# Down panels four chunks behind, the last two chunks apart, and a norm's second transposes inside the next panel

## The chip, the cores and the metric

The kernel runs on the eight cores of one Trainium2 chip, one program with different data per core and no exchange between them. The metric is the device time of the slowest core, in microseconds. The clock that the tables speak of is the one granted to TensorE (PE), as a share of 2.4 GHz: 1.0 or 0.5 (1.2 GHz).

## The reference, cut to what matters

One inference step of a two-layer decoder trunk, all in float32: 528 prompt tokens (16 learned ones and 512 of the prompt) and 8 sample tokens, model width 1024.

```python
def conv_ffn(h, ffn_state, w_in, conv_w, conv_b, w_down):
    up, gate = jnp.split(h @ w_in, 2, axis=-1)           # 1024 -> 2 x 2816
    ext = jnp.concatenate([ffn_state.astype(up.dtype), up], axis=1)
    a = dwconv_valid(ext, conv_w) + conv_b               # causal, width 3
    return (jax.nn.silu(a) * gate) @ w_down, ext[:, -(FFN_CONV_WIDTH - 1):]
...
for i in range(DEPTH):                                   # 2 layers
    h = rms_norm(x, norm_mix[i])
    m = retention(h) if i == 0 else short_conv(h)
    x = x + m
    h = rms_norm(x, norm_ffn[i])
    x = x + conv_ffn(h)
return rms_norm(x, norm_final)
```

The retention and short-convolution mixers, the states that are returned, and the sample tokens' part are left out here; the change doesn't touch them.

## The kernel before, in words

Each core owns 66 prompt tokens, six tokens of halo before them and one sample token: 73 rows. All weights stream through every core, in 228 panels of 128 x 1024 floats (512 KB), in the order in which PE uses them. SyncE (SP) issues the loads into a ring of 34 slots; a load waits until the panel that had the slot has been used.

**Splitting.** To multiply in full precision, each panel is split into two float32r parts. ScalarE (ACT) copies it to the high part (`hi(w)`, line 745), VectorE (DVE) subtracts that from the raw panel and writes the low part in place (`lo(w)`, line 1037). PE then multiplies three times per 512 columns, high by high, low by high, high by low (`three`, lines 452 to 454). There are nine slots for high parts, so `hi(w)` waits until panel w - 9 has been used. The order of `hi` and `lo` among the other work of ACT and DVE is written out by hand, and each engine runs its list strictly in that order.

**An FFN.** The hidden width is cut in 11 chunks (`CHUNKS`) of 256. Chunk i takes four input panels (up and gate side by side, into one PSUM bank) and, `LAG` chunks later, two down panels, which accumulate into banks 4 and 5. Between them a chunk passes this chain: ACT copies the bank to `UG` with the norm's factor (line 920, `evac`), PE transposes it (line 665, `transpose_ug`), ACT copies the up half and forms the first convolution term (lines 926 and 934, `up_copy`), DVE adds two terms (line 1262, `conv`), ACT applies silu (line 939), DVE multiplies by the gate (line 1268, `z_chunk`), ACT and DVE split the product (lines 943 and 1272, `z_hi_chunk` and `z_lo_chunk`). Iteration i of ACT and DVE handles `evac(i)` and the rest of the chain of chunk i - 1, and splits the panels nine places ahead. After the last input chunk PE has the remaining down panels: those of chunks 7 and 8, with the transposes of chunk 10 between the first two, and then `down_last`.

**`down_last`** takes the four panels of chunks 9 and 10 column half by column half: first the left 512 columns of all four, so that DVE can add that half to x while PE does the right 512. It waits for `z_lo` of each chunk.

**A norm.** DVE adds the left half to x (line 1227); PE transposes it in the middle of the right half of `down_last` (line 491, bank 6); DVE multiplies by the gain (line 1051), ACT and DVE split (lines 788 and 1056). Then the same for the right half, with the transposes into bank 7 at the head of `next_h`. The norm's factor itself comes later, as the scale of `evac`. Norms 1, 2 and 3 are the ones ahead of FFN 0, of the short convolution and of FFN 1 and run through `next_h`; norm 4 is the last.

**The end.** x is multiplied by the last gain in two halves; ACT scales the left half by the norm's factor (line 1026), DVE the right half (line 1379), and SP issues four stores of y (lines 435 to 439), two for each half, and waits for all stores.

Of the kernel before, what the change touches and what calls it, by code (L numbers as in the profile page):

```python
# [41 lines left out]
NT = 1 + HALO + SHARE  # L42
# [14 lines left out]
N_RET = 64  # L57
IN = 4
CHUNKS = JF // 2
LAG = 3  # L60
FFN_PANELS = (IN + 2) * CHUNKS
T_BANK = (7, 1, 0, 2, 3)
VB_BANK = (5, 6, 7, 4)
# [89 lines left out]
def build(nc, io):  # L153
# [8 lines left out]
    with ctx:  # L162
# [66 lines left out]
        with ExitStack() as s:  # L229
            XG = sb("x_gained", [P, D], F32, s)  # L230
# [19 lines left out]
        sent = sem("sent")  # L250
# [117 lines left out]
        @block.sync  # L368
        def _(sp):
            def wait_free(kind, n):  # L370

                release, at = RING[kind, n][2]
                if release == "x":
                    sp.wait_ge(lo_ready, x_place(at) + 1)
                if release == "w":
                    sp.wait_ge(panel_used, at + 1)
                if release == "features":
                    sp.wait_ge(panel_used, W_K + 2 * HEADS)
                if release == "keys":
                    sp.wait_ge(score_done, HEADS)  # L380
                    sp.wait_ge(kd_t, 1)
                    sp.wait_ge(ks_kept, 1)
                if release == "s":
                    sp.wait_ge(state_sent[at], 16)
                if release == "rest":
                    sp.wait_ge(panel_used, N_RET)
                    sp.wait_ge(sent, 16)

            def load(w):
                wait_free("w", w)  # L390
                src = io["w_ret"][w] if w < N_RET else io["w_all"][w - N_RET]
                sp.dma_start(raw(w), src).then_inc(raw_in[RING["w", w][0]], 16)

            def load_x(k):
                sp.dma_start(raw_x(k), io["x_feat"][k]).then_inc(raw_in[RING["x", k][0]], 16)

            def load_state(h):
                wait_free("s", h)
                sp.dma_start(state(h), io["states"][h]).then_inc(raw_in[RING["s", h][0]], 16)

            sp.dma_start(GF4[:], io["gain_cols"]).then_inc(gain_in, 16)
            load_x(0)
            load(0)
            for k in range(1, KD):
                load_x(k)
            load(1)
            sp.dma_start(COS[:], io["cos_all"]).then_inc(tab_in, 16)
            sp.dma_start(SIN[:], io["sin_all"]).then_inc(tab_in, 16)
            load(2)
            load(3)  # L410
            sp.dma_start(X[0:NQP, :], io["x_own"]).then_inc(own_in, 16)
            load(4)
            load(5)
            sp.dma_start(XTOK[:], io["x_tokens"]).then_inc(xtok_in, 16)
            sp.dma_start(CSO[0:NQP], io["cos_sin_own"]).then_inc(own_tab_in, 16)
            sp.dma_start(GAM[:], io["gammas"]).then_inc(own_tab_in, 16)
            sp.dma_start(KDEC[:], io["k_decay"]).then_inc(own_tab_in, 16)
            load(6)
            load(7)
            sp.dma_start(PR[0:NQP], io["mask"]).then_inc(mask_in, 16)  # L420
            sp.dma_start(CF[:], io["ffn_consts"]).then_inc(small_in, 16)
            sp.dma_start(CC[:], io["conv_consts"]).then_inc(conv_in, 16)
            for w in range(W_Q, W_O):
                load(w)
            for h in range(HEADS):
                load_state(h)
            for w in range(W_O, W_ALL):
                load(w)
                if RING["w", w][2] == ("w", W_FFN[1]):
                    sp.dma_start(GB[0:NQP, :], io["last_gain"].partition_broadcast(NQP)).then_inc(gb_in, 16)  # L430
            sp.wait_ge(gf_kept, 12)
            sp.dma_start(io["ffn_last"], GF[:]).then_inc(sent, 16)
            sp.dma_start(io["conv_last"], GC[:]).then_inc(sent, 16)
            sp.wait_ge(y_first, 1)
            sp.dma_start(io["y"][0:64, 0:512], XG[0:64, 0:512]).then_inc(sent, 16)
            sp.dma_start(io["y"][64:NT, 0:512], XG[64:NT, 0:512]).then_inc(sent, 16)
            sp.wait_ge(y_ready, 1)
            sp.dma_start(io["y"][0:64, 512:], XG[0:64, 512:]).then_inc(sent, 16)
            sp.dma_start(io["y"][64:NT, 512:], XG[64:NT, 512:]).then_inc(sent, 16)
            sp.wait_ge(sent, 16 * (1 + 6))  # L440
            for h in range(HEADS):
                sp.wait_ge(state_sent[h], 16)

        @block.tensor
        def _(pe):
# [7 lines left out]
                pe.matmul(out, xl, wh, start=False, stop=False)  # L453
                return pe.matmul(out, xh, wl, start=False, stop=last)  # L454

            def main(w, p, bank, n=NT):

                panel_ready(w + p)
                for kk in range(2):
                    k = 2 * p + kk  # L460
                    done = three(PS[0:n, bank, :], HH[:, k, 0:n], HL[:, k, 0:n], w + p, 512 * kk, k == 0, k == KD - 1)
                done.then_inc(panel_used, 1)
# [24 lines left out]
                        done.then_inc(acc_done, 1)  # L487

            def transpose_x(half, bank, n):
                for k in range(4):  # L490
                    done = pe.transpose(PS[:, bank, k * n:(k + 1) * n], X[0:n, (4 * half + k) * P:(4 * half + k + 1) * P],
                                        IDENT[0:n, 0:n])
                done.then_inc(h_t, 1)
# [153 lines left out]

            def next_h(norm, w, bank):

                pe.wait_ge(x_new, 2 * norm)  # L650
                transpose_x(1, 7, NT)
                pe.wait_ge(h_lo, 2 * norm + 1)
                main(w, 0, bank)
                main(w, 1, bank)
                pe.wait_ge(h_lo, 2 * norm + 2)
                for p in range(2, IN):
                    main(w, p, bank)
# [73 lines left out]
        def _(act):  # L731
            fn = act.activation

            def hi(w):

                if w >= W_ALL:
                    return
                raw_arrived(act, "w", w)
                before = SPLITS[w][1]
                if before >= 0:  # L740
                    act.wait_ge(panel_used, before + 1)
                if w == N_RET + NW:
                    act.wait_ge(sent, 16)
                    act.wait_ge(panel_used, N_RET)
                fn(split(w)[0], raw(w), ACT.Copy).then_inc(hi_ready, 1)  # L745
# [165 lines left out]
            def ffn(l, norm):  # L911
# [10 lines left out]
                def up_copy(i):  # L922
                    act.wait_ge(ug_t, base + i + 1)
                    if i == 0:
                        act.wait_ge(state_cols, 2 + 4 * l)
                    fn(UPC[:, 2 * i:2 * i + 2, 2:], cols(2 + i % 2, 4, NT)[:, 0:2, :], ACT.Copy).then_inc(up_copied, 1)


                    act.wait_ge(up_copied, base + i + 1)
                    if i >= 2:  # L930
                        act.wait_ge(z_mul, base + i - 1)
                    for t in range(2):
                        j = 2 * i + t
                        fn(AC[:, i % 2, t, :], UPC[:, j, 0:NT], ACT.Identity, scale=CF[:, l, 2, j:j + 1],
                           bias=CF[:, l, 5, j:j + 1]).then_inc(conv_first, 1)
# [36 lines left out]
                i = CHUNKS - 1  # L972
                w = ffn_in(l, i) + LEAD
                up_copy(i - 1)
                up_copy(i)
                hi(w)
                silu(i - 1)
                silu(i)
                z_hi_chunk(i - 1)
                z_hi_chunk(i)  # L980
                hi(w + 1)
                hi(w + 2)

            act.wait_ge(small_in, 16)
            ffn(0, 1)
# [38 lines left out]
            act.wait_ge(r_ready, 5)  # L1024
            act.wait_ge(xg_ready, 1)
            fn(XG[0:NT, 0:512], XG[0:NT, 0:512], ACT.Copy, scale=R[0:NT, :]).then_inc(y_first, 1)

        @block.vector
        def _(dve):
# [218 lines left out]
            def ffn(l, norm, bank):  # L1248
                base = CHUNKS * l

                def conv(i):
                    c = CF[:, l, :, :]
                    at = 4 * (base + i)
                    for n in range(1, 3):
                        for t in range(2):
                            j = 2 * i + t
                            a = AC[:, i % 2, t, :]
                            if n == 1:
                                dve.wait_ge(conv_first, 2 * (base + i) + t + 1)
                            else:  # L1260
                                dve.wait_ge(conv_step, at + t + 1)
                            stt(a, UPC[:, j, n:NT + n], c[:, 2 + n, j:j + 1], a, ALU.mult, ALU.add).then_inc(conv_step, 1)
# [39 lines left out]
                i = CHUNKS - 1  # L1302
                w = ffn_in(l, i) + LEAD
                conv(i - 1)
                conv(i)
                z_chunk(i - 1)
                z_chunk(i)
                lo(w)
                z_lo_chunk(i - 1)
                z_lo_chunk(i)  # L1310
                lo(w + 1)
                lo(w + 2)

            dve.wait_ge(small_in, 16)
            ffn(0, 1, 0)
# [227 lines left out]
```

## Time and profile before

| | us |
|---|---|
| median of 3 runs (lowest to highest) | 458.67 (458.3 to 458.71) |
| the profiled execution's own time | 458.63 |
| its span on the slowest core, first to last instruction | 456.8 |
| spans of the eight cores | 454.6 to 456.8 |
| PE busy | 429.8 (94%) |
| DVE busy | 360.8 (79%) |
| ACT busy | 331.4 (73%) |

Times inside a profile count from the start of the span. FFN 0 begins at about 200 us on core 6 and ends at 299; the short convolution runs to 349, FFN 1 from there to 450. In FFN 0 the end of the last input chunk is at 283.7 us and `down_last` begins at 292.0.

How to read a timeline row: start, duration, engine, line, operation, the tile written and the tiles read with their shapes, how many instructions the row merges, and in square brackets the idle time of the engine just before it with what ended it. A merged row's duration runs from the start of the first to the end of the last; consecutive instructions overlap by some 0.1 us, so the step from one to the next is shorter than one's duration.

### The profile page before, as it was taken

Reading aid. Unit: us, or ns where it says so; the run is one execution under the profiler, and the core shown is the slowest. Engines: PE = TensorE matmul, PEld = TensorE weight load, DVE = VectorE, ACT = ScalarE, POOL = GpSimd, SP = SyncE. Lnnn points to the kernel's source line nnn. Section 1 sums busy time; section 2 is a strip of 40 time slices with the busy share of each in tenths; the row PEclk is TensorE's granted clock in tenths of the full one; section 3 lists DMA queues with packets and bytes.
Section 4 is the critical chain, followed back from the end, with each engine's and each line's share of the span. In section 5 each row is a group of like instructions: output and inputs, shape, how many; then the busy total and the mean of one; then the engine's idle time right before and its main releaser. Section 6 shows DMA issues by size and latency. Waiting matters only on the chain.

```text
span 456.8 us, 5896 instructions; the slowest of 8 cores (454.6 to 456.8 us)
## 1 busy us (share of the span) xinstructions
PE 429.8 (94%) x2049; PEld 277.4 (61%) x2049; DVE 360.8 (79%) x512; ACT 331.4 (73%) x473; POOL 28.9 (6%) x53
## 2 busy tenths in 40 slices
PE   1999999999999999999999999899998999999983
PEld 1999975664555545656666666456654665666641
DVE  2645779964444469979989999889998989999992
ACT  4516667765544387759999998979685698999981
POOL 1022312010111000000000000100020000000000
PEclk9999999999999999999999999899999999999987
DMA  7999999999974573999999999999999999999901
GB/s 204 317 328 300 324 340 339 321 310 343 341 246 140 137 206 81 334 285 319 346 336 323 332 333 334 330 311 325 344 332 324 328 332 319 339 329 344 317 18 26
DMA packets 37329, 131.73 MB, mean 288 GB/s; under 512 B 4834, under 2 KB 5170, under 8 KB 37092
## 3 DMA queue, kind: packets, MB, share of 16 engines
q1 hardware_dynamic: 36580, 129.00, 87.8%
q10 hardware_dynamic: 720, 2.36, 1.3%
q8 instruction: 16, 0.26, 0.2%
q14 instruction: 13, 0.11, 0.1%
HBM read 128.58 MB, written 2.76 MB: 288 GB/s over the span
## 4 chain that ended last, share of the span: by engine, by line
PE 71%; DVE 16%; ACT 7%; issue 3%; DMA 1%; SPq 0%; ACTq 0%
PE ps L452 16%; PE ps L454 16%; PE ps L453 16%; PE ps L508 11%; PE ps L586 7%; DVE w_lo L1037 6%; DVE w_lo_keys L1037 4%; ACT w_hi L745 2%; ACT w_hi_more L745 2%; PE ps L542 2%; PE ps L615 2%; DMA w_raw<-in_w_ret 1%; PE ps L665 1%; PE ps L621 1%; DVE h_full L1051 1%
## 5 line engine op out<-in xcount | busy, mean ns | idle before, releaser
L1037 DVE TENSOR_TENSOR w_lo<-w_raw,w_hi 128x1024 fp32r<-128x1024 f32 x106 | 129.2, 1244 | 35.0 <-ACT w_hi L745 34.2
L745 ACT ACTIVATE w_hi<-w_raw 128x1024 fp32r<-128x1024 f32 x106 | 109.0, 1050 | 38.2 <-DMA w_raw<-in_w_ret 21.4
L452 PE MATMUL ps<-w_hi,h_hi 128*73 128x512 f32 (+1 forms) x204 | 81.4, 399 | 2.4 <-DVE w_lo L1037 1.1
L453 PE MATMUL ps<-w_hi,h_lo 128*73 128x512 f32 (+1 forms) x204 | 80.3, 394 | 0.0
L1037 DVE TENSOR_TENSOR w_lo_keys<-w_raw_keys,w_hi 128x1024 fp32r<-128x1024 f32 x57 | 68.5, 1219 | 9.0 <-ACT w_hi L745 9.0
L745 ACT ACTIVATE w_hi<-w_raw_keys 128x1024 fp32r<-128x1024 f32 x57 | 58.9, 1051 | 12.7 <-PE ps L454 12.7
L454 PE MATMUL ps<-w_lo,h_hi 128*73 128x512 f32 (+1 forms) x158 | 62.2, 394 | 0.0
L452 PEld LDWEIGHTS ps<-w_hi,h_hi 128*73 128x73 f32 (+1 forms) x204 | 29.1, 143 | 22.4 <-DVE w_lo L1037 2.1
L453 PEld LDWEIGHTS ps<-w_hi,h_lo 128*73 128x73 f32 (+1 forms) x204 | 29.2, 143 | 16.5
L508 PE MATMUL ps<-x_all_hi,w_hi 128*128 128x266 f32 x128 | 27.5, 298 | 10.0 <-DVE w_lo L1037 10.0
L454 PE MATMUL ps<-w_lo_keys,h_hi 128*73 128x512 f32 (+1 forms) x90 | 35.5, 394 | 0.0
L1037 DVE TENSOR_TENSOR w_lo<-w_raw,w_hi_more 128x1024 fp32r<-128x1024 f32 x28 | 33.7, 1220 | 2.0 <-ACT w_hi_more L745 1.9
L586 PE MATMUL ps<-scores_t,x_tokens 128*128 128x424 f32 (+1 forms) x80 | 31.3, 530 | 0.0
L454 PEld LDWEIGHTS ps<-w_lo,h_hi 128*73 128x73 f32 (+1 forms) x158 | 22.6, 143 | 14.0
L745 ACT ACTIVATE w_hi_more<-w_raw 128x1024 fp32r<-128x1024 f32 x28 | 28.6, 1045 | 0.0
L508 PEld LDWEIGHTS ps<-x_all_hi,w_hi 128*128 128x128 f32 x128 | 21.2, 200 | 10.0 <-DVE w_lo L1037 10.0
L508 PE MATMUL ps<-x_all_lo,w_hi 128*128 128x266 f32 x128 | 27.3, 296 | 0.0
L508 PE MATMUL ps<-x_all_hi,w_lo 128*128 128x266 f32 x128 | 27.2, 295 | 0.0
L452 PE MATMUL ps<-w_hi,z_hi 128*73 128x512 f32 x64 | 26.7, 417 | 0.4 <-DVE w_lo_keys L1037 0.3
L452 PE MATMUL ps<-w_hi_more,h_hi 128*73 128x512 f32 x68 | 26.9, 396 | 0.0
L453 PE MATMUL ps<-w_hi_more,h_lo 128*73 128x512 f32 x68 | 26.8, 394 | 0.0
L1037 DVE TENSOR_TENSOR w_lo_keys<-w_raw_keys,w_hi_more 128x1024 fp32r<-128x1024 f32 x21 | 25.3, 1220 | 1.2 <-ACT w_hi_more L745 1.2
(168 smaller groups left out, 739.7 us busy)
## 6 DMA issues: line engine op xcount, KB each, us to landing
w_raw<-in_w_all SPq DMA_DIRECT2D x88, 512.0 KB, 19.1
w_raw_keys<-in_w_all SPq DMA_DIRECT2D x60, 512.0 KB, 19.0
w_raw<-in_w_ret SPq DMA_DIRECT2D x46, 512.0 KB, 19.0
w_raw_keys<-in_w_ret SPq DMA_DIRECT2D x18, 512.0 KB, 17.5
w_raw_more<-in_w_all SPq DMA_DIRECT2D x16, 512.0 KB, 18.8
x_tokens<-in_x_tokens SPq DMA_DIRECT2D x1, 2560.0 KB, 22.0
w_raw<-in_x_feat SPq DMA_DIRECT2D x8, 266.0 KB, 7.4
w_raw<-in_states SPq DMA_DIRECT2D x2, 512.0 KB, 19.2
```

Source lines behind the costliest of these rows:

```text
L452: pe.matmul(out, xh, wh, start=first, stop=False)
L453: pe.matmul(out, xl, wh, start=False, stop=False)
L454: return pe.matmul(out, xh, wl, start=False, stop=last)
L508: done = pe.matmul(PS[:, 4 * (h % 2) + 2 * e + half, 0:TH], a, b[:, k, half * TH:(half + 1) * TH], start=k == 0 and n == 0, stop=k == KD - ...
L542: done = pe.matmul(PS[0:NQ, bank + half, 0:TH], QT[:, 2 * h + e, :], KR[:, 2 * h + e, half * TH:(half + 1) * TH], start=e == 0, stop=e == 1)
L586: done = pe.matmul(PS[:, 5 + d % 3, 0:PT_W], XTOK[0:mn, j, d * P:(d + 1) * P], PT[0:mn, j, :], start=j == 0, stop=j == 4)
L615: done = pe.matmul(PS[0:NQ, h, :], QS[:, 2 * h + e, :], state(h)[:, DV * e:DV * e + DV], start=False, stop=e == 1)
L621: pe.matmul(PS[:, VB_BANK[h], :], SEL[0:NQ, :], O[0:NQ, h, :], start=True, stop=True).then_inc(vb_done, 1)
L665: done = pe.transpose(PS[:, 2 + i % 2, n * NT:(n + 1) * NT], UG[0:NT, i % 2, n * P:(n + 1) * P], IDENT[0:NT, 0:NT])
L745: fn(split(w)[0], raw(w), ACT.Copy).then_inc(hi_ready, 1)
L1037: tt(split(w)[1], raw(w), split(w)[0].bitcast(F32), ALU.subtract).then_inc(lo_ready, 1)
L1051: tt(HF[:, 4 * half:4 * half + 4, 0:n], cols(bank, 4, n), GF4[:, norm, 4 * half:4 * half + 4, :].broadcast_to([P, 4, n]), ALU.mult).then_i ...
```

## The change

It does four things. `LAG` goes from 3 to 4: chunk i's down panels follow the input panels of chunk i + 4, in the panel order, in the weights' layout and in the loops of PE, ACT and DVE. In the last iteration of ACT and DVE the first split (`hi(w)`, `lo(w)`) moves between the work of chunks 9 and 10, and four panels are split after the z parts where two were. In `next_h` PE starts the next panel's first half (k = 0) once `h_lo` of the left half is there, and the right half's transposes follow in the middle of that panel. The two stores of y's right half are issued by ACT instead of SP.

```diff
-LAG = 3
+LAG = 4
...
             sp.dma_start(io["y"][64:NT, 0:512], XG[64:NT, 0:512]).then_inc(sent, 16)
-            sp.wait_ge(y_ready, 1)
-            sp.dma_start(io["y"][0:64, 512:], XG[0:64, 512:]).then_inc(sent, 16)
-            sp.dma_start(io["y"][64:NT, 512:], XG[64:NT, 512:]).then_inc(sent, 16)
             sp.wait_ge(sent, 16 * (1 + 6))
...
-            def main(w, p, bank, n=NT):
+            def main(w, p, bank, n=NT, norm=0):
 
                 panel_ready(w + p)
                 for kk in range(2):
+                    if norm and kk == 1:
+
+                        pe.wait_ge(x_new, 2 * norm)
+                        transpose_x(1, 7, NT)
                     k = 2 * p + kk
...
             def next_h(norm, w, bank):
 
-                pe.wait_ge(x_new, 2 * norm)
-                transpose_x(1, 7, NT)
                 pe.wait_ge(h_lo, 2 * norm + 1)
-                main(w, 0, bank)
+                pe.wait_ge(x_new, 2 * norm - 1)
+                main(w, 0, bank, NT, norm)
                 main(w, 1, bank)
...
                 w = ffn_in(l, i) + LEAD
                 up_copy(i - 1)
+                hi(w)
                 up_copy(i)
-                hi(w)
                 silu(i - 1)
                 silu(i)
                 z_hi_chunk(i - 1)
                 z_hi_chunk(i)
-                hi(w + 1)
-                hi(w + 2)
+                for p in range(1, 2 * LAG - 3):
+                    hi(w + p)
...
             fn(XG[0:NT, 0:512], XG[0:NT, 0:512], ACT.Copy, scale=R[0:NT, :]).then_inc(y_first, 1)
+            act.wait_ge(y_ready, 1)
+            act.dma_start(io["y"][0:64, 512:], XG[0:64, 512:]).then_inc(sent, 16)
+            act.dma_start(io["y"][64:NT, 512:], XG[64:NT, 512:]).then_inc(sent, 16)
...
                 conv(i - 1)
+                lo(w)
                 conv(i)
                 z_chunk(i - 1)
                 z_chunk(i)
-                lo(w)
                 z_lo_chunk(i - 1)
                 z_lo_chunk(i)
-                lo(w + 1)
-                lo(w + 2)
+                for p in range(1, 2 * LAG - 3):
+                    lo(w + p)
```

## Rows read from the trace of the kernel before

**Rows 1.** Busy time by stretches, core 6: window, its length, engines, PE clock, DMA.
```profile
230.00:284.00 54.00, 54.00 (x256) 34.00 (x255) 52.15 (x79) 49.99 (x77) 0.00 (x0) 1.00 1.00 332
...
292.00:296.00 4.00, 3.97 (x11) 2.34 (x12) 3.51 (x4) 4.00 (x5) 0.00 (x0) 0.57 1.00 322
```

The engines stand in the order PE, weight load, DVE, ACT, POOL, each with its instructions; then the granted clock, the DMA engines' share and GB/s.

**Rows 2.** The view of the cores: span and mean granted clock.
```profile
core 0: 454.6 us, clock 0.996
...
core 6: 456.8 us, clock 0.988
```

**Rows 3.** Timeline of ACT, core 6: starts of iterations 2, 3, 4, 5, 9, 10; FFN 1's 10.
```profile
219.75 0.67 ACT L920 ACTIVATE up_gate<-ps,r_own 73x512 f32<-73x512 f32 x1
...
225.87 0.67 ACT L920 ACTIVATE up_gate<-ps,r_own 73x512 f32<-73x512 f32 x1
...
235.24 0.67 ACT L920 ACTIVATE up_gate<-ps,r_own 73x512 f32<-73x512 f32 x1
...
243.64 0.67 ACT L920 ACTIVATE up_gate<-ps,r_own 73x512 f32<-73x512 f32 x1
...
277.22 0.67 ACT L920 ACTIVATE up_gate<-ps,r_own 73x512 f32<-73x512 f32 x1
...
283.94 0.68 ACT L920 ACTIVATE up_gate<-ps,r_own 73x512 f32<-73x512 f32 x1 [0.71 <-PE ps L454]
...
434.23 0.68 ACT L920 ACTIVATE up_gate<-ps,r_own 73x512 f32<-73x512 f32 x1 [0.46 <-PE ps L454]
```

**Rows 4.** The waits of PE, core 6: total, times, longest (us).
```profile
PE ps L452 <- DVE z_lo L1272: 3.9, 2, 1.9
```

**Rows 5.** Timeline of PE, core 6, end of FFN 0.
```profile
289.25 0.39 PE L452 MATMUL ps<-w_hi_more,z_hi 128*73 128x512 f32 x1
...
292.03 0.43 PE L452 MATMUL ps<-w_hi_more,z_hi 128*73 128x512 f32 x1 [1.94 <-DVE z_lo L1272]
...
296.39 0.40 PE L452 MATMUL ps<-w_hi_more,z_hi 128*73 128x512 f32 x1
...
297.78 0.42 PE L491 MATMUL ps<-ident,x_own 73*128 73x73 f32 x4
...
300.38 0.47 PE L491 MATMUL ps<-ident,x_own 73*128 73x73 f32 x4 [0.78 <-DVE x_own L1227]
```

**Rows 6.** Timeline of PE, core 0, end of FFN 0: first and fifth half panel of `down_last`.
```profile
292.23 0.43 PE L452 MATMUL ps<-w_hi_more,z_hi 128*73 128x512 f32 x1 [1.92 <-DVE z_lo L1272]
...
295.38 0.40 PE L452 MATMUL ps<-w_hi_more,z_hi 128*73 128x512 f32 x1
```

**Rows 7.** Timeline of ACT, core 6, end of FFN 0.
```profile
286.64 0.27 ACT L926 ACTIVATE up_ext<-ps 128x146 f32<-128x146 f32 x1
...
288.63 1.05 ACT L745 ACTIVATE w_hi<-w_raw 128x1024 fp32r<-128x1024 f32 x1
...
290.79 1.99 ACT L745 ACTIVATE w_hi<-w_raw_more 128x1024 fp32r<-128x1024 f32 x2
```

**Rows 8.** Timeline of DVE, core 6, end of FFN 0 and the norm behind it.
```profile
285.60 1.22 DVE L1037 TENSOR_TENSOR w_lo<-w_raw,w_hi_more 128x1024 fp32r<-128x1024 f32 x1 [0.25 <-ACT w_hi_more L745]
...
288.10 1.73 DVE L1262 SCALAR_TENSOR_TENSOR conv_sum<-up_ext,ffn_consts,conv_sum 128x73 f32<-128x73 f32 x8
...
292.02 3.49 DVE L1037 TENSOR_TENSOR w_lo_more<-w_raw_more,w_hi 128x1024 fp32r<-128x1024 f32 x3
...
299.22 0.46 DVE L1056 TENSOR_TENSOR h_lo<-h_full,h_hi 128x292 fp32r<-128x292 f32 x1 [0.52 <-ACT h_hi L788]
```

**Rows 9.** Timeline of the end, core 6; last row: ACT's earlier issues, min/median/max ns.
```profile
452.09 0.48 DVE L1379 TENSOR_SCALAR x_gained<-x_gained,r_own 73x512 f32<-73x512 f32 x1
...
453.43 0.54 SPq L436 DMA_DIRECT2D out_y<-x_gained  x1
...
454.54 0.50 SPq L439 DMA_DIRECT2D out_y<-x_gained  x1
...
L867 ACTq DMA_DIRECT2D out_ret_s<-w_raw x2: 338/340/343, 181.8 to 184.7; - x2
```

## The prediction

> **What bounds the kernel now.** I read the page first, then the cores, then the timelines of TensorE (PE), ScalarE (ACT) and VectorE (DVE) at the two places that the change touches. Between 230 and 284 us PE has no hole at all while DVE is busy 52.2 and ACT 50.0 of the 54 us [rows 1], so only the remaining holes elsewhere can be won. The cores compute the same amount, yet core 0 needs 454.6 us and core 6, the slowest, 456.8; their mean granted clocks are 0.996 and 0.988 [rows 2]. That difference belongs to the sum.
>
> In a feed-forward block (FFN) every weight panel is first split by ACT (`hi`) and DVE (`lo`), and PE uses it 1 to 2 us later. ACT starts the iterations i = 2, 3, 4 and 5 of FFN 0 at 219.75, 225.87, 235.24 and 243.64 [rows 3]: 6.12 us for an iteration that splits four panels, 9.37 for the first that splits six and copies two z chunks, 8.40 for each later one. In the last stretch ACT reaches the copy of chunk 10 0.71 us before PE has filled its bank [rows 3], 0.46 us in FFN 1. So PE, ACT and DVE run nearly level.
>
> The one large hole stands at the end of each FFN: `down_last` waits for `z_lo` of chunk 9, 3.9 us in two waits [rows 4]. On core 6 the half panel before it starts at 289.25 and should end 0.7 later; the next starts at 292.03 [rows 5], 2.1 us late. What follows is slow too: its four half panels take from 292.03 to 296.39, 4.36 us, where the next two take 1.39 (296.39 to 297.78) [rows 5]. Core 0, with the same stall, takes 3.15 us for the four (292.23 to 295.38) [rows 6]. The granted clock of core 6 falls to its lower level (1.2 GHz instead of 2.4) behind the stall and core 0's does not, and that costs 1.2 us. (The mean from 292 to 296 is 0.57 [rows 1], so 3.4 of the 4 us were at half.) Rows 2 fit: two falls, 2.2 us.
>
> **Part 1, four chunks behind.** No instruction is added or removed: 66 panels per FFN, in another order. Iteration 3 now has four panels and iteration 4 is the first with six. After PE has filled chunk 10, six down panels precede `down_last` instead of four, so the z chain has 2.8 us more. What is late next? The code gives the tail of both engines: `up_copy(9)`, `hi(w)`, `up_copy(10)`, two silus, two z copies, and only then `hi` of the last four panels, which are now exactly those of `down_last`. Before, the first of the four had been split ahead of the convolutions and the second between z and `z_lo`. The wait for z becomes a wait for panels.
>
> Its size, with core 6's times in FFN 0. Iteration 3 starts at 225.87 as before. Iteration 9 starts at 225.87 + 6.12 + 9.37 + 4 x 8.40 = 274.96, against 277.22: 2.26 earlier, the time of the two splits not yet made. PE has filled chunk 10 two panels earlier, at 283.94 - 2 x 1.39 = 281.2 (a panel is two half panels, 1.39 [rows 5]); ACT arrives at 274.96 + 6.72 - 0.71 = 280.97, so the copy starts at 281.2. From there to `up_copy(9)` it was 2.70 us (283.94 to 286.64) [rows 3, 7], giving 283.9; then 1.0 for the copy with its convolution terms, 0.95 for `hi(w)`, 1.0 for `up_copy(10)`: done at 286.9. DVE reaches `conv(9)` two splits earlier and without its 0.25 wait: 288.10 - 2 x 1.135 - 0.25 = 285.6 (a split is (3.49 - 1.22) / 2 = 1.135) [rows 8]. Half of the eight convolution steps is 0.87, the split between them 1.135, the other half 0.87: `conv(10)` ends at 288.4. Before, ACT began the next split 0.96 after the end of the convolutions (289.83 to 290.79) [rows 7, 8]; now that is `hi` of the first of the last four, 289.35 to 290.4, and `lo` of it ends at 291.6. PE could have begun at 290.0 and begins at 291.7: a stall of 1.7 us, not 2.1. The other three come 1.135 apart, where a half panel at full clock takes 0.70, so the fourth starts at 295.1 and the second column half at 295.8. Before it was 296.39 with the clock fallen and about 295.2 without: with a clock that holds, this end gains 0.6 us on core 6 and loses 0.6 on core 0. Splitting the last two chunks apart on the two engines is in this count; DVE idles 0.75 us behind the last `z_lo`, for `hi`, where a panel's split used to fill in.
>
> FFN 1 repeats it, but ACT's wait for chunk 10, which the new tail nearly loses, was 0.25 us shorter there [rows 3]: gain 0.35. The extra four-panel iteration costs 6.12 on ACT against 4 x 1.39 + 0.2 for PE, so 0.3 us of PE's lead is used up. At the tail the splits decide anyway, so I count it at nothing; if it did come through whole, 0.3 per FFN.
>
> **The clock.** If the low stretch falls on half panels that wait 1.135 apart, they go 1.28 apart and the remainder reaches the second column half, 0.5 to 0.7 us in all; if it falls wholly on unpaced matmuls, half of those 3.4 us, 1.7. In place of one hole of 2.1 us there are one of 1.7 and three of 0.45; no row shows what such a pattern does to the clock. The long hole is shorter, so I take fewer falls: one on the slowest core, +0.6, between none (core 0 at both ends [rows 2]) and two at the full price, 3.4. The Trainium skill ("TensorE: Matmul & The Clock Gate", HAM oscillation) says that waits between groups of matmuls can bring the clock down again each time; core 6 agrees, core 0 does not. By that rule alone both ends would fall, which is rival 2.
>
> **Part 2, the second transposes.** PE used to stand 0.78 us until x's second half was added (300.38) [rows 5]. Now it first does k = 0 of the next panel, as soon as `h_lo` of half 0 is there (299.22 + 0.46 = 299.68 [rows 8]): 0.7 us of work, then the transposes at about 300.45, 0.06 later than before. It is no gain: the next panel of that projection, and the two after it, wait for DVE, whose gain multiply, `lo` and `h_lo` of half 1 follow the transposes in order. The hole closes and opens again one panel on. Three norms by +0.06: +0.2. Bounds: -0.6 in all, if one of the three places were PE's, and +0.3.
>
> **Part 3, y's second half.** SP's four issues of y run one behind the other; the second ends at 453.97, the fourth at 455.04 [rows 9]. Now ACT issues the last two. It waits for DVE's half, ready at 452.57 (452.09 + 0.48), 0.86 ahead of SP's second issue, and nothing is queued behind it; ACT's earlier issues took 0.34 us each [rows 9]. So SP's second issue is the last, and the end comes 1.07 us sooner; I take 1.05. Upper bound 1.07; lower 0.3, if two queues issuing at once slow each other, which no row shows. The Trainium skill ("DMA: Bandwidth & Descriptors", Issuing engines are not separate DMA queues) says that issuing from several engines saves only the sequencer's time: by it 1.07, and nothing of the time to completion.
>
> **Sum.** -0.6 - 0.35 + 0.2 - 1.05 = -1.8 with no fall, -1.2 with one: span 456.8 - 1.2 = 455.6. The profiled execution took 458.63 for that span (1.8 around it), the median is 458.67, so they are the same: 458.63 - 1.2 = 457.4.
>
> **Rivals.** (1) The clock holds at both ends on every core: -1.8, 456.8 us. For it, core 0 held it through a longer stall; against, the slowest of eight cores counts. Chance 0.2. (2) The slowest core falls at both ends, or y's issues save only half: -0.4 to -0.8, 458.0. Chance 0.28. (3) The stall is gone, with the last panels split in time: each end gains 2.1 + 1.2, 6.6 in all, 451 us. Against it, the order of `hi` in the code and ACT and DVE busy without a gap in the tail. Chance 0.03. (4) Slower: the low stretch begins late and lies on the unpaced second column half at both ends of one core: -1.8 + 3.4 = +1.6, 460.2 us. It decides once the two falls cost over 2.7 us together; one such fall gives 458.5. Chance 0.07. The forecast, one fall at 0.5 to 0.7 and parts 2 and 3 as priced, has 0.42: 457.1 to 457.7.
>
> **How the numbers follow.** A measurement of this kernel tells 0.2% (0.9 us) from no change, so faster is under 457.75 and slower over 459.6. Faster holds the forecast, rivals 1 and 3: 0.65. Same is rival 2: 0.28. Slower 0.07. The range 456.6 to 458.6 leaves out rivals 3 and 4 and edges of the others. The predicted time is 457.4 us.
>
> **What would show it.** In the profile after: no wait of PE for `z_lo`, but one of 1.5 to 1.9 us for `w_lo` at each end, then three of 0.3 to 0.5; ACT's iterations 6.12, 6.12, 9.37, 8.40; PE's 0.78 before the second transposes gone, with waits for `w_lo` just behind; SP's second y issue the last of the four; spans of the cores within 1 us, none below 454.6. A stall for panels under 1 us, or over 2.5, would make part 1 wrong; SP issues over 0.7 us long, part 3.

## The result and the profile after: 1.2 us slower

| | before | after |
|---|---|---|
| median (13 runs each) | 458.67 us | 459.88 us |
| ratio after / before, 95% interval | | 1.0031 [1.0023, 1.0039] |
| the profiled execution's own time | 458.63 | 459.88 |
| span of the slowest core | 456.8 (core 6) | 458.1 (core 2) |
| spans of the eight cores | 454.6 to 456.8 | 456.4 to 458.1 |

The forecast was 457.4 us and the range 456.6 to 458.6; the kernel is slower, and the time lies outside the range. The fastest core shows more than the slowest: 456.4 against 454.6 us. In some executions, of whatever kernel, the cores of one die or of both run at a lower clock and the time is 20 to 50 us longer; every ratio below leaves these out, the medians of the experiments count them. In the changed kernel the three products are lines 449 to 451, `transpose_x` 493, `evac` 921, `z_hi_chunk` 944, `lo` 1041, `z_chunk` 1272 and `z_lo_chunk` 1276.

Timeline of ACT, core 2: starts of iterations 2, 3, 4, 5, 9 and 10 of FFN 0, with the z copies of iterations 3 and 4 (they answer to [rows 3]).

```profile
220.00 0.67 ACT L921 ACTIVATE up_gate<-ps,r_own 73x512 f32<-73x512 f32 x1
226.12 0.67 ACT L921 ACTIVATE up_gate<-ps,r_own 73x512 f32<-73x512 f32 x1
...
228.38 0.33 ACT L944 ACTIVATE z_hi<-conv_sum 128x146 fp32r<-128x146 f32 x1 [0.64 <-DVE conv_sum L1272]
...
233.01 0.67 ACT L921 ACTIVATE up_gate<-ps,r_own 73x512 f32<-73x512 f32 x1
...
235.26 0.33 ACT L944 ACTIVATE z_hi<-conv_sum 128x146 fp32r<-128x146 f32 x1 [0.64 <-DVE conv_sum L1272]
...
242.38 0.67 ACT L921 ACTIVATE up_gate<-ps,r_own 73x512 f32<-73x512 f32 x1
...
275.98 0.67 ACT L921 ACTIVATE up_gate<-ps,r_own 73x512 f32<-73x512 f32 x1
...
282.31 0.69 ACT L921 ACTIVATE up_gate<-ps,r_own 73x512 f32<-73x512 f32 x1 [0.33 <-PE ps L451]
```

Iterations 2, 3 and 4 take 6.12, 6.89 and 9.37 us; (275.98 - 242.38) / 4 = 8.40 is each of the next four. The second of them, iteration 3, was priced at 6.12. ACT stands 0.64 us in it until DVE has made z of chunk 1. The same wait was in the profile before, inside the iteration of 9.37, where it looked like part of the price of six panels:

```profile
228.13 0.33 ACT L943 ACTIVATE z_hi<-conv_sum 128x146 fp32r<-128x146 f32 x1 [0.64 <-DVE conv_sum L1268]
```

(ACT, core 6, before.) Now it stands in two iterations. PE feels it: between 230 and 284 us, where it had no hole before [rows 1], core 2 has two, both waits for a panel's low part:

```profile
238.95 0.43 PE L449 MATMUL ps<-w_hi_more,z_hi 128*73 128x512 f32 x1 [0.17 <-DVE w_lo_keys L1041]
...
240.81 0.45 PE L449 MATMUL ps<-w_hi,z_hi 128*73 128x512 f32 x1 [0.29 <-DVE w_lo L1041]
```

Timeline of PE, core 2, end of FFN 0 and the norm behind it (answers to [rows 5]): the four half panels, the right column half, the norm.

```profile
292.71 0.45 PE L449 MATMUL ps<-w_hi_more,z_hi 128*73 128x512 f32 x1 [1.61 <-DVE w_lo L1041]
...
293.85 0.45 PE L449 MATMUL ps<-w_hi,z_hi 128*73 128x512 f32 x1 [0.22 <-DVE w_lo L1041]
...
296.88 0.40 PE L449 MATMUL ps<-w_hi_more,z_hi 128*73 128x512 f32 x1
...
300.98 0.42 PE L493 MATMUL ps<-ident,x_own 73*128 73x73 f32 x4
...
303.08 0.45 PE L449 MATMUL ps<-w_hi,h_hi 128*73 128x512 f32 x1 [0.98 <-DVE w_lo_more L1041]
```

Timelines of ACT and DVE there: chunk 10's silu, the first split of the last four, and DVE around it.

```profile
289.43 0.33 ACT L940 ACTIVATE conv_sum<-conv_sum 128x146 f32<-128x146 f32 x1 [1.16 <-DVE conv_sum L1266]
...
290.36 1.04 ACT L746 ACTIVATE w_hi_more<-w_raw 128x1024 fp32r<-128x1024 f32 x1
```

```profile
289.79 0.31 DVE L1272 TENSOR_TENSOR conv_sum<-conv_sum,ps 128x146 f32<-128x146 f32 x1 [0.18 <-ACT conv_sum L940]
...
290.49 0.31 DVE L1276 TENSOR_TENSOR z_lo<-conv_sum,z_hi 128x146 fp32r<-128x146 f32 x1 [0.17 <-ACT z_hi L944]
291.43 1.23 DVE L1041 TENSOR_TENSOR w_lo<-w_raw,w_hi_more 128x1024 fp32r<-128x1024 f32 x1 [0.64 <-ACT w_hi_more L746]
```

The wait for `z_lo` is gone and one for panels of about the same length stands in its place, as forecast, but later in the run. Where before ACT and DVE were busy through the tail, ACT now stands 1.16 us for chunk 10's convolution and DVE 0.18 + 0.17 + 0.64 = 0.99 us around the z parts.

The end of the kernel, core 2 (answers to [rows 9]):

```profile
451.43 0.68 DVE L1231 TENSOR_TENSOR x_own<-x_own,ps 73x512 f32<-73x512 f32 x1 [1.31 <-PE ps L451]
...
454.37 0.54 ACTq L1029 DMA_DIRECT2D out_y<-x_gained  x1
454.60 0.55 SPq L435 DMA_DIRECT2D out_y<-x_gained  x1
454.95 0.75 ACTq L1030 DMA_DIRECT2D out_y<-x_gained  x1
455.19 0.58 SPq L436 DMA_DIRECT2D out_y<-x_gained  x1
```

SP's wait for the stores, first before, then after:

```profile
SPq L162 <- DMA out_y<-x_gained: 1.2, 1, 1.2
```

```profile
SPq L162 <- DMA out_y<-x_gained: 1.7, 1, 1.7
```

**The clock.** The windows view of all cores finds the half clock at the end of FFN 0 on cores 0 and 1, at the end of FFN 1 on cores 2, 4 and 7, and nowhere on 3, 5 and 6. The stretch 445.00 to 448.40 us on core 2 and core 6:

```profile
445.00:448.40 3.40, 3.40 (x9) 1.66 (x8) 1.90 (x2) 1.56 (x3) 0.00 (x0) 0.50 0.00 0
...
445.00:448.40 3.40, 3.18 (x14) 1.72 (x15) 2.30 (x3) 0.65 (x2) 0.00 (x0) 1.00 0.00 0
```

So the change is best read on two cores without a fall, before's core 0 [rows 2, 6] and after's core 6. On core 6 of after iteration 2 starts at 219.09, the last four panels at 291.77, the right column half at 295.94:

```profile
291.77 0.45 PE L449 MATMUL ps<-w_hi_more,z_hi 128*73 128x512 f32 x1 [1.62 <-DVE w_lo L1041]
...
295.94 0.39 PE L449 MATMUL ps<-w_hi_more,z_hi 128*73 128x512 f32 x1
```

Before, core 0's iteration 2 started at 219.96. From there to the four half panels it was 72.27 us (292.23) and is 72.68; to the right column half it was 75.42 (295.38) and is 76.85. One FFN end costs 1.43 us more: 0.4 until the first of the four panels, and 1.0 because the four now come 1.14 us apart, where before the first three came 0.70 apart and only the fourth waited.

### The profile page after: what moved, and what is told of

It is laid out like the page before. It is cut to its first block, busy times and chain, and to the rows that moved or that the text cites. A ratio compares the mean times of both kernels' runs of the same rounds, so it can differ in the third digit from the quotient of the medians.

```text
span 458.1 us, 5896 instructions; the slowest of 8 cores (456.4 to 458.1 us)
## 1 busy us (share of the span) xinstructions
PE 429.6 (94%) x2049; PEld 275.4 (60%) x2049; DVE 360.7 (79%) x512; ACT 331.4 (72%) x473; POOL 30.9 (7%) x53
## 4 chain that ended last, share of the span: by engine, by line
PE 58%; DVE 24%; ACT 10%; issue 4%; DMA 2%; SPq 1%; ACTq 0%
PE ps L449 13%; PE ps L451 12%; PE ps L450 12%; PE ps L510 9%; DVE w_lo_keys L1041 9%; DVE w_lo L1041 8%; PE ps L588 7%; ACT w_hi L746 4%; ACT w_hi_more L746 3%; DMA w_raw<-in_w_ret 2%; DVE conv_sum L1266 2%; PE ps L544 2%; PE ps L617 1%; DVE w_lo_more L1041 1%; ACT conv_sum L935 1%
## 5 line engine op out<-in xcount | busy, mean ns | idle before, releaser
L449 PE MATMUL ps<-w_hi,h_hi 128*73 128x512 f32 (+1 forms) x196 | 78.5, 400 | 5.2 <-DVE w_lo_more L1041 2.0
L450 PE MATMUL ps<-w_hi,h_lo 128*73 128x512 f32 (+1 forms) x196 | 77.2, 394 | 0.0
L451 PE MATMUL ps<-w_lo,h_hi 128*73 128x512 f32 (+1 forms) x162 | 63.8, 394 | 0.0
L449 PEld LDWEIGHTS ps<-w_hi,h_hi 128*73 128x73 f32 (+1 forms) x196 | 27.9, 143 | 26.2 <-DVE w_lo_more L1041 2.9
L450 PEld LDWEIGHTS ps<-w_hi,h_lo 128*73 128x73 f32 (+1 forms) x196 | 28.0, 143 | 15.4
L451 PE MATMUL ps<-w_lo_keys,h_hi 128*73 128x512 f32 (+1 forms) x86 | 33.9, 394 | 0.0
L449 PE MATMUL ps<-w_hi,z_hi 128*73 128x512 f32 x72 | 29.7, 412 | 1.0 <-DVE w_lo L1041 0.5
L449 PE MATMUL ps<-w_hi_more,h_hi 128*73 128x512 f32 x76 | 30.2, 397 | 0.1
L450 PE MATMUL ps<-w_hi_more,h_lo 128*73 128x512 f32 x76 | 29.9, 394 | 0.0
L450 PE MATMUL ps<-w_hi,z_lo 128*73 128x512 f32 x72 | 28.8, 400 | 0.0
```

The source lines that it names most:

```text
L449: pe.matmul(out, xh, wh, start=first, stop=False)
```

## The experiments

Ten kernels in three groups, each timed in five rounds beside the kernel before (458.88, 458.90 and 458.88 us). The kernels of one group ran on one chip. Ratios are to the kernel before, with 95% intervals.

| kernel | median us | ratio |
|---|---|---|
| y_act | 458.30 | 0.9990 [0.9980, 1.0000] |
| norm_only | 458.95 | 1.0001 [0.9992, 1.0010] |
| lag_only | 460.12 | 1.0032 [1.0020, 1.0044] |
| lag_together | 457.68 | 0.9978 [0.9970, 0.9987] |
| after_together | 457.26 | 0.9964 [0.9950, 0.9977] |
| after_zlate | 458.28 | 0.9988 [0.9979, 0.9997] |
| tail_first | 456.74 | 0.9955 [0.9942, 0.9967] |
| best | 455.44 | 0.9922 [0.9909, 0.9934] |
| before_zlate | 459.87 | 1.0026 [1.0015, 1.0036] |
| best_one_store | 466.27 | 1.0161 [1.0147, 1.0175] |

**y_act: the kernel before, with y's right half issued by ACT.**

```diff
-            sp.wait_ge(y_ready, 1)
-            sp.dma_start(io["y"][0:64, 512:], XG[0:64, 512:]).then_inc(sent, 16)
-            sp.dma_start(io["y"][64:NT, 512:], XG[64:NT, 512:]).then_inc(sent, 16)
...
+            act.wait_ge(y_ready, 1)
+            act.dma_start(io["y"][0:64, 512:], XG[0:64, 512:]).then_inc(sent, 16)
+            act.dma_start(io["y"][64:NT, 512:], XG[64:NT, 512:]).then_inc(sent, 16)
```

> The kernel before with the two stores of y's right half issued by ACT, nothing else. My theory from the profile after: SP's second issue is now the last (0.6 us earlier than the fourth was, because each of the four takes 0.54 to 0.75 us when two queues issue together), but the wait behind the last issue grew from 1.2 to 1.7 us, so the whole part saves 0.5 to 0.6 us: 458.1, ratio 0.9988. The rival, my prediction: 1.05 us, 457.6, ratio 0.9977. A third: nothing, ratio 1.0000. In the profile: the time from ACT's last scaling (line 1026) to the end of the span was 4.0 us in the kernel before; 3.5 by the theory, 2.95 by the rival.

Measured: 0.6 us less by the medians, 0.5 by the ratio, whose interval ends at 1.0000. Its end, core 0:

```profile
451.79 0.48 DVE L1379 TENSOR_SCALAR x_gained<-x_gained,r_own 73x512 f32<-73x512 f32 x1
...
452.88 0.75 ACTq L1026 DMA_DIRECT2D out_y<-x_gained  x1
453.13 0.57 SPq L436 DMA_DIRECT2D out_y<-x_gained  x1
```

```profile
SPq L162 <- DMA out_y<-x_gained: 1.8, 1, 1.8
```

From DVE's half to the end of the last issue it is 453.70 - 451.79 = 1.91 us, before 455.04 - 452.09 = 2.95 [rows 9]: 1.04 us of issuing are saved, as forecast. But the wait behind it is 1.8 us instead of 1.2, so about half is left. No run shows why it is longer: two engines issue at once, and the same bytes leave in less time.

**norm_only: the kernel before, with the second transposes in the panel.**

```diff
-                pe.wait_ge(x_new, 2 * norm)
-                transpose_x(1, 7, NT)
                 pe.wait_ge(h_lo, 2 * norm + 1)
-                main(w, 0, bank)
+                pe.wait_ge(x_new, 2 * norm - 1)
+                main(w, 0, bank, NT, norm)
```

> The kernel before with only the second transposes moved into the panel behind. Theory: they come 0.1 us later at each of three norms because the k = 0 products stand ahead of them, DVE's chain behind them decides, and the stall reappears as a wait for w_lo one panel on: +0.2 to +0.3 us in all, 458.9, ratio 1.0006. Rival: PE's lead of one half panel is kept somewhere, -0.6 us, ratio 0.9987. In the profile: PE's wait for x_own (0.8 us, three times) gone, waits for w_lo of 0.7 to 1.0 us instead, the second panel behind each norm starting 0.05 to 0.15 us later than before, counted from the addition of x's left half.

Measured: no difference. PE, core 0, at norm 2:

```profile
301.66 0.46 PE L452 MATMUL ps<-w_hi,h_hi 128*73 128x512 f32 x1 [1.00 <-DVE w_lo_more L1040]
```

The hole of 0.78 us [rows 5] has closed, and a panel later one of 1.0 stands where 0.28 stood before. A stall filled with work taken from behind is no gain where the next panel waits for another engine.

**lag_only: the kernel before, with `LAG` 4 and the last two chunks apart.** Both parts of the change to the FFN, nothing of the norms and y.

> Only the distance of four chunks with the last two chunks apart. Theory: iteration 3 costs ACT 6.88 us, not 6.12, since ACT stands 0.64 us for z of the chunk two behind in it, and the last four panels are split behind the last z: the right column half of the last down panels starts 1.2 us later than in the kernel before on a core whose clock held in both, at each of the two ends; against cores whose clock fell before about level. In sum on the slowest core +1.3 to +1.9 us, 460.0 to 460.5, ratio 1.003 to 1.004. Rival, the prediction's count: -0.9 us with no fall of the clock, -0.3 with one, ratio 0.998 to 0.999. ACT's iterations 2 to 5: 6.1, 6.9, 9.4, 8.4 by the theory, 6.1, 6.1, 9.4, 8.4 by the rival.

Measured: 1.2 us slower, alone as much as the whole change costs, and as expected. On its core 0 ACT's iterations 2 to 5 take 6.14, 6.89, 9.37 and 8.41 us and PE stands 1.68 us for `w_lo` ahead of the last four panels.

**lag_together: only `LAG` 4.** The tail of before stays: both convolutions in one go, then z, with one split behind each group.

```diff
-LAG = 3
+LAG = 4
...
-                hi(w + 1)
-                hi(w + 2)
+                for p in range(1, 2 * LAG - 3):
+                    hi(w + p)
...
-                lo(w + 1)
-                lo(w + 2)
+                for p in range(1, 2 * LAG - 3):
+                    lo(w + p)
```

> The distance of four chunks, but the last two chunks together as in the kernel before: up_copy(9), up_copy(10), then hi(w); on DVE both convolutions and both z parts, then lo(w), then the z_lo parts. If splitting the chunks apart matters, this shows it. Theory: lo(w) fills the 0.8 us in which DVE now waits for ACT between the last z_lo and the next split, so the first split behind the z parts ends sooner; but its panel is only the fifth from the end and hi of the last four still stands behind the last z_hi. DVE ends up 0.2 to 0.5 us earlier than in lag_only at each end, ratio to lag_only 0.998 to 0.999. Rival: apart is what keeps the chain short; together costs 0.9 us more per end because conv of chunk 9 waits for up_copy(10), ratio to lag_only 1.002 to 1.004.

Measured: 1.2 us faster than before and 2.4 faster than lag_only, where the theory had 0.2 to 0.5 at each end. PE, core 0:

```profile
290.10 0.45 PE L452 MATMUL ps<-w_hi_more,z_hi 128*73 128x512 f32 x1 [0.48 <-DVE w_lo L1037]
...
291.68 0.46 PE L452 MATMUL ps<-w_hi_more,z_hi 128*73 128x512 f32 x1
...
292.82 0.45 PE L452 MATMUL ps<-w_hi,z_hi 128*73 128x512 f32 x1 [0.23 <-DVE w_lo L1037]
...
295.85 0.39 PE L452 MATMUL ps<-w_hi_more,z_hi 128*73 128x512 f32 x1
```

DVE, the same place:

```profile
286.48 1.73 DVE L1262 SCALAR_TENSOR_TENSOR conv_sum<-up_ext,ffn_consts,conv_sum 128x73 f32<-128x73 f32 x8
288.21 0.70 DVE L1268 TENSOR_TENSOR conv_sum<-conv_sum,ps 128x146 f32<-128x146 f32 x2
288.83 1.22 DVE L1037 TENSOR_TENSOR w_lo<-w_raw,w_hi_more 128x1024 fp32r<-128x1024 f32 x1
...
290.41 1.22 DVE L1037 TENSOR_TENSOR w_lo<-w_raw,w_hi_more 128x1024 fp32r<-128x1024 f32 x1
```

DVE has no hole. The panel ahead of the last four comes late (0.48 us), but these four start their split at 290.41 instead of 291.43; ACT's copies of chunk 9 stand 0.11 us apart in the two runs, so that is 0.9 us earlier. By the same 0.11, the right column half begins 0.9 earlier (295.85 against 296.88). The one stall of 1.6 us has become one of 0.48 and small ones, and no core of this run shows the half clock at either end.

**after_together: the changed kernel with the tail of before.**

> The changed kernel with one thing undone: the first split of the tail stands behind both chunks' convolutions again, as in the kernel before. Theory: splitting the chunks apart costs 0.9 us at each end and with it the clock's fall, wherever else the change is made: 457.4 to 457.8, ratio 0.997 to 0.998, against 1.0031 for the changed kernel. Rival: it matters only without the norm's transposes and y's stores, ratio 1.000 to 1.003. PE's stall at the head of the last down panels 0.5 us and 0.1 to 0.4 for the others by the theory, 1.6 by the rival; mean clocks of the cores up to 0.998 by the theory.

Measured: 2.6 us under the changed kernel by the medians, a ratio lower by 0.0067. Parts 2 and 3 do not matter for it: the split of the two chunks costs no less with them than without.

**after_zlate: the changed kernel, z copies of iterations 2 to 4 later.**

```diff
-                    if 2 <= i <= LAG:
-                        z_hi_chunk(i - 2)
                     if i >= 1:
                         up_copy(i - 1)
+                    if 2 <= i <= LAG:
+                        z_hi_chunk(i - 2)
...
+                    lo(w + 1)
                     if 2 <= i <= LAG:
                         z_lo_chunk(i - 2)
-                    lo(w + 1)
```

> The changed kernel with the z copy of the chunk two behind (iterations 2 to 4 only) moved behind up_copy on ACT and behind one more split on DVE. Theory: ACT's 0.64 us wait for z in each of these iterations was what made iteration 3 cost 6.88 us instead of the 6.12 of the prediction; moved, iterations 2, 3 and 4 cost 5.6 to 6.2, 6.0 to 6.3 and 8.6 to 9.0, iteration 9 starts 1.2 to 2 us sooner, and the tails with it as far as PE's own pace lets them: 458.4 to 459.0, ratio 0.9995 to 1.0008 against 1.0031. Rival: DVE, not ACT, sets the pace in these iterations, the wait moves elsewhere and iteration 3 stays at 6.7 to 6.9: ratio 1.003.

Measured: 1.6 us under the changed kernel by the medians (2.0 by the ratios). ACT, core 0, iterations 3, 4 and 5:

```profile
226.30 0.67 ACT L920 ACTIVATE up_gate<-ps,r_own 73x512 f32<-73x512 f32 x1
228.82 0.31 ACT L943 ACTIVATE z_hi<-conv_sum 128x146 fp32r<-128x146 f32 x1
232.65 0.67 ACT L920 ACTIVATE up_gate<-ps,r_own 73x512 f32<-73x512 f32 x1
...
241.47 0.67 ACT L920 ACTIVATE up_gate<-ps,r_own 73x512 f32<-73x512 f32 x1
```

The wait of 0.64 us is gone. Iterations 2 to 4 take 6.34, 6.35 and 8.82, 21.5 us together, where the changed kernel takes 6.12 + 6.89 + 9.37 = 22.4. The start is carried through to the end of the FFN: PE is busy for all of the 54 us from 230 to 284 again, and the right column half comes 75.99 us behind iteration 2 (295.95 - 219.96) instead of 76.85. On two cores without a fall, this one and the changed kernel's core 6, from iteration 2 to the end of the span it is 235.6 against 237.3 us, 1.7 for two ends. The clock has a part in the medians, as the changed kernel's slowest core had one fall and no core of this profile has any.

**tail_first and best.** tail_first is lag_only with y from ACT and chunk 9 taken through the tail wholly ahead of chunk 10, with a split in each place where an engine would wait:

```diff
                 silu(i - 1)
-                silu(i)
+                hi(w + 1)
                 z_hi_chunk(i - 1)
+                silu(i)
+                hi(w + 2)
                 z_hi_chunk(i)
-                for p in range(1, 2 * LAG - 3):
+                for p in range(3, 2 * LAG - 3):
...
                 lo(w)
+                z_chunk(i - 1)
                 conv(i)
-                z_chunk(i - 1)
-                z_chunk(i)
+                lo(w + 1)
                 z_lo_chunk(i - 1)
+                z_chunk(i)
+                lo(w + 2)
                 z_lo_chunk(i)
-                for p in range(1, 2 * LAG - 3):
+                for p in range(3, 2 * LAG - 3):
```

best adds the later z copies of after_zlate.

> Four chunks behind, y's right half from ACT, norms as before, and in the tail chunk 9 is carried through first: silu, z and z_lo of chunk 9 between the splits, then those of chunk 10, so that three of the last five splits stand among the z parts. Theory: neither engine waits for the other in the tail; the first of the last four down panels starts 0.5 to 0.8 us sooner than with the chunks together, PE's stall there under 0.3 us, the others 0.3 to 0.5 each, the right column half 0.3 us sooner: 456.6 to 457.1, ratio 0.9955 to 0.9965. Rival: each change of chunk costs a wait on the other engine, 0.2 us five times, and it is level with the chunks together: 457.2 to 457.4, ratio 0.997.

> The kernel of the run before this one with the z copies of iterations 2 to 4 moved as in the second run of this call. Theory: both gains hold together, the tails start another 0.6 us sooner until PE's own pace is the limit: 455.6 to 456.4, ratio 0.993 to 0.995. Rival: PE's pace is the limit at once, level with the run before, 0.996.

Measured: 456.74 and 455.44 us. PE, core 2 of best:

```profile
289.93 0.43 PE L449 MATMUL ps<-w_hi_more,z_hi 128*73 128x512 f32 x1
291.19 0.45 PE L449 MATMUL ps<-w_hi,z_hi 128*73 128x512 f32 x1 [0.38 <-DVE w_lo L1039]
292.62 0.45 PE L449 MATMUL ps<-w_hi,z_hi 128*73 128x512 f32 x1 [0.52 <-DVE w_lo_more L1039]
...
294.50 0.39 PE L449 MATMUL ps<-w_hi_more,z_hi 128*73 128x512 f32 x1
```

The splits of the last four no longer stand behind z of chunk 10, no stall is longer than about 0.5 us, and the right column half starts at 294.50, 2.4 us ahead of the changed kernel (2.1 with the 0.3 by which this core's iteration 2 starts sooner, 219.70).

**before_zlate: the kernel before with the later z copies.**

> The kernel before (three chunks behind), with only the z copies of iterations 2 and 3 moved: on ScalarE behind the copy of the up half, on VectorE behind one more split. Theory, that late z copies pay because they let the early iterations run level, and that this is independent of the lag: 0.5 to 1.2 us less than the kernel before per run, as 1.8 us came in the two pairs with the lag at four, so a ratio of 0.997 to 0.999. Rival, that the wait of 0.6 us for z at the start of iteration 3 exists only with the lag at four, as the iteration ahead of it is a short one there: ratio 1.000, within 0.1%.

Measured: 1.0 us slower, which neither theory had. PE and ACT, core 1:

```profile
224.82 0.46 PE L452 MATMUL ps<-w_hi_more,z_hi 128*73 128x512 f32 x1 [0.97 <-DVE z_lo L1272]
```

```profile
284.85 0.68 ACT L920 ACTIVATE up_gate<-ps,r_own 73x512 f32<-73x512 f32 x1 [2.17 <-PE ps L454]
```

Three chunks behind, PE wants z of chunk 0 at 224 us, and now waits 0.97 us for its low part; ACT reaches chunk 10 2.17 us ahead of PE instead of 0.71 [rows 3]. The order of the z copies and the lag belong together: early copies cost ACT 0.64 us in iteration 3 and, with a lag of four, in 4; late ones cost PE about 1 us in each FFN unless the lag is four. That shows on cores whose clock held, 456.5 to 457.1 us against 454.6 before; the slowest cores differ by less, as before's had fallen twice and this one's once. My theory, that the two are independent, is wrong.

**best_one_store: best with one store of 73 rows for each half of y.**

```diff
-            sp.dma_start(io["y"][0:64, 0:512], XG[0:64, 0:512]).then_inc(sent, 16)
-            sp.dma_start(io["y"][64:NT, 0:512], XG[64:NT, 0:512]).then_inc(sent, 16)
-            sp.wait_ge(sent, 16 * (1 + 6))
+            sp.dma_start(io["y"][0:NT, 0:512], XG[0:NT, 0:512]).then_inc(sent, 16)
+            sp.wait_ge(sent, 16 * (1 + 4))
```

(and the same on ACT)

> The fastest kernel so far (lag four, chunk 9 wholly ahead of chunk 10 in the tail, late z copies, right half of y issued by ScalarE), with each half of y stored by one DMA of 73 rows instead of two of 64 and 9. Theory, that the end is set by the last issue plus its completion: the second issue of each queue, 0.5 to 0.75 us, goes, so the span is 0.5 to 0.8 us shorter than in that kernel: 454.8 us if it runs at 455.4 again. Rival, that completion is set by the bytes and the two queues' common rings: the wait behind the last issue grows from 1.75 to 2.3 us or more and nothing is won.

Measured: 10.8 us slower than best. The wait for the stores, core 7, and one of the windows behind the issues:

```profile
SPq L162 <- DMA out_y<-x_gained: 13.6, 1, 13.6
```

```profile
454.00:456.00 2.00, 0.00 (x0) 0.00 (x0) 0.00 (x0) 0.00 (x0) 0.00 (x0) 0.50 0.07 26
```

The DMA engines' mean share is 0.07, about one engine of 16, and they move 26 GB/s. The 292 KB of y therefore take some 11 us. The Trainium skill ("DMA: Bandwidth & Descriptors", Why a DMA increments its semaphore by 16 and not by 1) says that a store issued from SP or ACT is shared among as many engines, up to 16, as divide its row count, which for 73 rows is one; the share of 0.07 agrees. The cut at row 64 is what makes the short end.

## Why the prediction was wrong, step by step

The slowest core went from 456.8 to 458.1 us, +1.3, where the sum said -1.2. The two traces (core 6 before, core 2 after) give the 2.5 us between them. Two rows of before that were not shown, ACT's iteration 2 of FFN 1 and DVE's last addition to x:

```profile
370.27 0.67 ACT L920 ACTIVATE up_gate<-ps,r_own 73x512 f32<-73x512 f32 x1
...
449.68 0.68 DVE L1227 TENSOR_TENSOR x_own<-x_own,ps 73x512 f32<-73x512 f32 x1 [1.30 <-PE ps L454]
```

- **Start and norm 1:** iteration 2 begins at 220.00 instead of 219.75, +0.25. Of this 0.16 had come by DVE's addition of x's left half ahead of norm 1 (196.73 instead of 196.57), which nothing of the change precedes; 0.09 is norm 1 (norm_only has 0.11 on core 0).
- **End of FFN 0:** right column half at 296.88 instead of 296.39; without the 0.25 that is +0.24. The sum had -0.6.
- **Norms 2 and 3:** by FFN 1's iteration 2 (370.87 instead of 370.27, +0.60) another 0.11 has come. With norm 1 that is 0.20, and the sum had 0.2 for three norms.
- **FFN 1:** DVE's last addition to x starts at 451.43 instead of 449.68, +1.75; less the 0.60 that has come up to there, +1.15. The sum had -0.35 and, for the one fall, +0.6.
- **The end:** from that addition to the end of the span 6.67 us instead of 7.12: -0.45. The sum had -1.05.

**The step that failed first is "Iteration 3 starts at 225.87 as before. Iteration 9 starts at 225.87 + 6.12 + ...".** It took iteration 3 to be a copy of iteration 2. But iteration 2's z copy finds its z ready, iteration 3's waits 0.64 us for it, and the iteration takes 6.89. Iteration 9 starts at 275.73 on core 6's scale (275.98 - 0.25), not at 274.96, and from there every number of the tail comes out 0.7 to 0.9 late, PE's among them: ACT's copy of chunk 10, which waits for PE, starts at 282.06 on that scale instead of 281.2, the split of the first of the last four ends at about 292.4 instead of 291.6, the right column half comes at 296.6 instead of 295.8. The misses of 0.84 and 0.9 at the two ends are this term, but for 0.15 of the second, which is the clock's. after_zlate takes it out and gives 1.6 us back by the medians; there the right column half comes 75.99 us behind iteration 2, where the prediction had 76.05 (295.8 - 219.75). So the rest of its count of this end was right. The row was in the profile before; it was read as part of the 9.37.

**The stall's move was right.** No wait for `z_lo`, 1.61 us for `w_lo` (forecast 1.7), then three waits of 0.22 between panels 1.14 apart (the step was forecast as 1.135, the waits as 0.3 to 0.5).

**"Splitting the last two chunks apart ... is in this count"** was right as a sum and never compared with leaving it out. lag_only and lag_together differ by it alone, 2.4 us, 1.2 an end; the medians of the eight spans in their profiles, with one fall in the one and none in the other, are 457.1 and 455.35, so 0.9 an end nearly without the clock. It makes chunk 10's silu wait for a convolution that stands behind a split, and since both engines' `hi` and `lo` of the last four panels stand behind z of chunk 10, all four are late. The row of 1.16 us on ACT is that wait. It was worth more than any term of the sum, with the sign against the change.

**The clock:** the forecast was fewer falls and one on the slowest core, and so it came: by the windows view, core 2 falls once, and no core twice. Falls at both ends of a core, rival 2's condition, came on none of the eight. The spans lie 1.7 us apart, not within 1. What one costs on core 2 is seen at FFN 1: its four half panels take 4.90 us (443.54 to 448.44), core 6's 4.15 (442.62 to 446.77), so 0.75 where 0.6 was taken, 0.15 of the miss. The rest is elsewhere: on cores without a fall the change had been forecast to lose 0.6 at an end and lost 1.4. There, too, 0.8 is iteration 3. Rival 4 ended on the right side by the wrong mechanism, a low stretch on the unpaced half; core 2's ends at the start of that half.

**"I count it at nothing"** of the extra four-panel iteration (0.3) held once the wait was out: in after_zlate PE has no hole from 225 to 290 us. In the changed kernel the wait came on top of it, and PE's lead did run out, by 0.17 and 0.29 us.

**Part 2** came as priced, in the place forecast (0.98 us one panel on). **Part 3**'s issuing was right, 1.04 us saved by y_act's rows, and its worth was not: the wait behind the last issue rose from 1.2 to 1.8. ACT's two issues took 0.54 and 0.75 us, not 0.34, which was read from its stores of another tile. The sum took nearly the upper bound of 1.07; the lower one, 0.3, was the nearer.

What stays open: the clock's falls at these ends came and went between executions of one program and between cores with the same stalls, so no run here says what decides a single one. In their profiled executions before had 11 falls at 16 ends of an FFN, y_act, norm_only and before_zlate, with the same stall of 1.9 us, 11, 5 and 3, after 5, lag_only 1, and after_zlate, with its stall no shorter than after's, none; lag_together, after_together, tail_first and best, whose stalls there stay near 0.5 us or under, had none. How much of their gain is the clock's was not measured by itself.

## What to carry to other kernels

When a schedule gets one more iteration of a kind, don't price it from the first of the kind: look at what each neighbour waits for, for a wait can be hidden in an iteration that is long for another reason. When in-order engines feed each other through a tail, every reordering has its own price, to be set against the order that it replaces, and the work that the last stage needs must not stand behind the longest chain: a split in each place where an engine would wait, as in best, gained 3.5 us where the change lost 1.2.

## What the runs showed of the hardware

Stores of y issued by two engines at the same time: the issues take 0.54 and 0.75 us on ACT and 0.55 and 0.58 on SP, against 0.47 to 0.55 for SP alone, and the wait behind the last issue is 1.7 to 1.8 us instead of 1.2, so issuing 1.0 us less brought 0.5. A store of 73 rows used one DMA engine of 16 (share 0.07, 26 GB/s); cut into 64 and 9 rows the same half of y was out within 1.8 us of the last issue.
